# An mLSTM output gate by logarithm and exponential, and out-projections begun inside the mixers

### What is the reference?

```python
for i in range(DEPTH_2):                     # 4 layers
    mod = cond @ ada_w[i] + ada_b[i]         # modulation: shift, scale, gate
    h = x * (1 + scale[0]) + shift[0]
    y = mixer_i(h)                           # ends with  @ w_out  (1024 x 1024)
    x = layer_norm(ALPHA * x + (1 + gate[0]) * y)
    h = x * (1 + scale[1]) + shift[1]
    y = (silu(h @ w_gate) * (h @ w_up)) @ w_down
    x = layer_norm(ALPHA * x + (1 + gate[1]) * y)
# inside the mLSTM mixer (i = 0):
o = sigmoid(h @ w_o)
y = (head_rms_norm(hs) * o) @ w_out
```

### What does the change do?

It has three parts. The mLSTM gate is no longer exp, plus one and reciprocal (the last two on VectorE) but exp(min(g, 0) - ln(1 + exp(-|g|))), with four passes on ScalarE and one on VectorE. `pace` is called no more in the four mixers or their out-projections; in feed-forwards after the first its rate is 0.6 in place of 0.5. The new `out_part` takes the first two out-projection pieces into banks of `scratch` and multiplies their k tiles 0 to 3, then 4 and 5, inside the mixer's loop; `out_project` adds 6 and 7. Beside these, the second query piece of the sliding window mixer is moved ahead of its loop, and the centering of x in the mLSTM goes from ahead of its loop into its first four steps.

```diff
+ADA_AHEAD, ADA_RATE, ADA_RATE_FFN = 7, 0.5, 0.6
...
+            def out_part(i, c, ks):
+                tag = ("mo", i, c)
+                if tag not in no:
+                    take(tag, OUT_NAMES[i], (c,))
+                    begun[c] = claim(scratch, "piece", *tag)
+                    scratch.held.append(begun[c])
+                t, bank = no[tag], begun[c]
+                w = w_tile(t)
+                for k in ks:
+                    pe.wait_ge(*at("dve_w_lo", t, 2 * k // KT))
+                    pe.wait_ge(*at("pool_lo", "y", i, k))
+                    for n in range(2):
+                        out, r = bank.ap[:, n * S:(n + 1) * S], slice(n * P, (n + 1) * P)
+                        pe.e.matmul(out, w[:, k, 0, r], y[:, k, 0, :], start=(k == 0 and n == 0), stop=False, skip_group_check=True)
+                        pe.e.matmul(out, w[:, k, 0, r], y[:, k, 1, :], start=False, stop=False, skip_group_check=True)
+                        m = pe.e.matmul(out, w[:, k, 1, r], y[:, k, 0, :], start=False, stop=(k == KT - 1), skip_group_check=True)
...
             def out_project(name, tag, idx, act, act_key, norm):
                 for c in range(4):
+                    if (*tag, c) in no:
+                        bank, second = begun[c], None
+                        out_part(tag[1], c, range(6, KT))
+                    else:
...
# mLSTM, TensorE (the gate pieces' banks are now freed by m_gate_log)
                     if 5 <= i < 9:
                         g_piece(i - 5)
+                    if i == 12:
+                        out_part(0, 0, range(4))
+                        out_part(0, 1, range(4))
                     if 7 <= i < 15 and i % 2:
                         head_square(("mlstm",), (i - 7) // 2, 2, scratch)
+                    if i == 13:
+                        out_part(0, 0, range(4, 6))
+                        out_part(0, 1, range(4, 6))
...
# sliding window: q_piece(1), q_swap(1) ahead of the loop, and
+                    if i in (18, 19):
+                        out_part(1, i - 18, range(4))
...
+                for c in range(2):
+                    out_part(1, c, range(4, 6))
# HGRN2: out_part(2, 0, range(4)) at i == 9, out_part(2, 1, range(4)) and both range(4, 6) at i == 10
# differential: out_part(3, 0 / 1, range(4)) at i == 18 / 20, both range(4, 6) at i == 21
...
# mLSTM, ScalarE
+                    if 7 <= i < 11:
+                        act.wait_ge(*at("dve_step", "m_gate_log", i - 7))
+                        act.e.activation(pair(q.g, i - 7), pair(q.g, i - 7), ACT.Exp).then_inc(*up("act_step", "m_gate", i - 7))
                     if 6 <= i < 10:
-                        evict(pair(q.g, i - 6), ("mg2", i - 6), ACT.Exp, scale=-1.0)
+                        evict(g, tag_g, ACT.Abs)
+                        act.e.activation(g, g, ACT.Exp, scale=-1.0)
+                        act.e.activation(g, g, ACT.Ln, bias=1.0)
...
# VectorE
-            def pace():
-                state["pieces"] += 1
-                while state["ada"] < len(TODO) and state["ada"] < ADA_AHEAD + ADA_RATE * state["pieces"]:
+            def pace(rate=ADA_RATE):
+                state["ada_due"] += rate
+                while state["ada"] < len(TODO) and state["ada"] < state["ada_due"]:
                     ada_step()
...
-                    dve.e.tensor_scalar(g, g, 1.0, None, ALU.add).then_inc(*up("dve_step", "m_gate_less", j))
-                    dve.e.reciprocal(g, g).then_inc(*up("dve_step", "m_gate", j))
+                        dve.e.scalar_tensor_tensor(out=g, in0=bank_of[("piece", "mg2", j)], scalar=0.0, in1=g, op0=ALU.min,
+                                                   op1=ALU.subtract).then_inc(*up("dve_step", "m_gate_log", j))
# and piece_begins(...) becomes ahead(...) in the four mixers
```

More of the change, by code:

```diff
@@ L197, in __init__ @@
     def __init__(self, banks):
-        self.banks, self.n = banks, 0
+        self.banks, self.n, self.held = banks, 0, []
     def next(self):
         self.n += 1
+        while self.banks[(self.n - 1) % len(self.banks)] in self.held:
+            self.n += 1
         return self.banks[(self.n - 1) % len(self.banks)]
 RAW, PARTS, AHEAD = 3, 3, 2
-ADA_AHEAD, ADA_RATE = 7, 0.5
+ADA_AHEAD, ADA_RATE, ADA_RATE_FFN = 7, 0.5, 0.6
 ARENA = 10760
@@ L446, in tensor_program @@
             scratch, proj = Ring(A_BANKS), Ring(B_BANKS)
-            firsts = []
+            firsts, begun = [], {}
             def claim(ring, *key):
@@ L595, in end @@
                     pass
+            def out_part(i, c, ks):
[14 more added lines that the diff above has]
+                        m = pe.e.matmul(out, w[:, k, 1, r], y[:, k, 0, :], start=False, stop=(k == KT - 1), skip_group_check=True)
+                if ks[-1] == KT - 1:
+                    m.then_inc(*up("pe_piece", *tag))
+                    scratch.held.remove(bank)
             def out_project(name, tag, idx, act, act_key, norm):
                 for c in range(4):
[L599 to L603, removed]
+                    if (*tag, c) in no:
+                        bank, second = begun[c], None
+                        out_part(tag[1], c, range(6, KT))
+                    else:
+                        take((*tag, c), name, (*idx, c))
+                        bank = claim(proj, "piece", *tag, c)
+                        second = claim(proj, "second", *tag) if c == 3 else None
+                        gemm_fm((*tag, c), bank, act, act_key, second=second)
                     norm.before(c)
@@ L941, in mlstm @@
                 m.then_inc(*up("pe_small", "x_guess"))
-                bank.freed = [("dve_step", "x_centered", KT - 1)]
+                bank.freed = [("dve_step", "x_guess")]
                 take(("mnar",), "mlstm_in_s", (0,), KT * P)
@@ L983, in g_piece @@
                 def g_piece(j):
-                    project(("mg2", j), "mlstm_in", (8 + j,), hk, ("act_out", "mg2", j))
+                    project(("mg2", j), "mlstm_in", (8 + j,), hk, ("dve_step", "m_gate_log", j))
                 def between(i):
@@ L1031, in swa @@
                 bank.freed = [("dve_step", "swap_sin", "sk")]
+                q_piece(1)
+                q_swap(1)
                 def scores(i, *banks):
@@ L1064, in between @@
                     j, n = divmod(i + 3, 4)
-                    if 1 <= j < 4 and n < 2:
+                    if 2 <= j < 4 and n < 2:
                         (q_piece, q_swap)[n](j)
+                    if i in (18, 19):
+                        out_part(1, i - 18, range(4))
                 attend(("swa",), 16, scores, lambda i: 2 * (i % 2 + 1), weights, q.pt, values, lambda i: ("act_exp", "swa", i, 1), between, 0, True)
+                for c in range(2):
+                    out_part(1, c, range(4, 6))
             def hgrn(hk):
@@ L1160, in hgrn @@
                         scores(i - 1)
+                    if i == 8:
+                        for z in range(2):
+                            A_BANKS[2 * z].freed = A_BANKS[2 * z + 1].freed = duo_freed[z]
+                    if i == 9:
+                        out_part(2, 0, range(4))
                     if 2 <= i < 10:
                         values(i - 2)
+                    if i == 10:
+                        out_part(2, 1, range(4))
                     if i >= 4 and i % 2 == 0:
                         head_square(("hgrn",), i // 2 - 2, 1, proj)
-                for z in range(2):
-                    A_BANKS[2 * z].freed = A_BANKS[2 * z + 1].freed = duo_freed[z]
+                    if i == 10:
+                        out_part(2, 0, range(4, 6))
+                        out_part(2, 1, range(4, 6))
             def diff(hk):
@@ L1209, in between @@
                         (q_piece, k_piece, v_piece)[n](j)
+                    if i in (18, 20):
+                        out_part(3, i // 2 - 9, range(4))
                     if 9 <= i < 25 and i % 4 == 1:
                         head_square(("diff",), (i - 9) // 4, 1, scratch, q.squares)
+                    if i == 21:
+                        out_part(3, 0, range(4, 6))
+                        out_part(3, 1, range(4, 6))
                 attend(("diff",), 16, scores, lambda i: i % 2 + 1, blocks_of(q.p), q.pt, values, lambda i: ("act_exp", "diff", i, 1), between, 2, True)
@@ L1627, in between @@
                         ahead("mg2", i - 5)
+                    if 7 <= i < 11:
+                        act.wait_ge(*at("dve_step", "m_gate_log", i - 7))
+                        act.e.activation(pair(q.g, i - 7), pair(q.g, i - 7), ACT.Exp).then_inc(*up("act_step", "m_gate", i - 7))
                     if 6 <= i < 10:
-                        evict(pair(q.g, i - 6), ("mg2", i - 6), ACT.Exp, scale=-1.0)
+                        g, tag_g = pair(q.g, i - 6), ("mg2", i - 6)
+                        evict(g, tag_g, ACT.Abs)
+                        act.wait_ge(*at("act_out", *tag_g))
+                        act.e.activation(g, g, ACT.Exp, scale=-1.0).then_inc(*up("act_step", "m_gate_exp", i - 6))
```

(70 more changed lines are left out.)

### Where does the old version spend its time?

How to read it: one execution, slowest core, us unless ns; L and a number is a source line. 1 busy time by engine, 2 the same in 40 slices (tenths; PEclk the granted TensorE clock), 3 DMA queues, 4 the chain that set the end, 5 groups by cost and what they waited for, 6 DMA issues and landing times.

```text
span 2495.0 us, 43892 instructions
## 1 busy us (share of the span) xinstructions
PE 2357.3 (94%) x18576; PEld 2242.9 (90%) x18576; DVE 1743.3 (70%) x2798; ACT 1206.8 (48%) x1858; POOL 372.5 (15%) x362
## 2 busy tenths in 40 slices
PE   3999989999999899998999989999999999889998
PEld 3898979999989899987999869999998999778997
DVE  5775878878757778768776677765887754675444
ACT  3454454555545464553544455444644534456433
POOL 1020120011201210010400204002002301203001
PEclk9999989999999899989999999999999999999999
DMA  7664756765657768754477434874732665322552
GB/s 290 233 238 149 282 214 253 287 254 211 213 184 253 261 229 303 271 195 152 155 301 270 186 119 166 296 267 184 276 130 102 256 221 183 119 102 102 189 185 83
DMA packets 74262, 521.58 MB, mean 209 GB/s; under 512 B 8234, under 2 KB 8398, under 8 KB 13010
## 3 DMA queue, kind: packets, MB, share of 16 engines
q1 hardware_dynamic: 74066, 518.77, 57.1%
HBM read 517.68 MB, written 1.05 MB: 208 GB/s over the span
## 4 chain that ended last, share of the span: by engine, by line
PE 83%; DVE 9%; DMA 3%; ACT 3%; POOL 1%; issue 1%; SPq 0%; POOLq 0%; DVEq 0%; ACTq 0%
PE banks_b L469 17%; PE banks_b L471 16%; PE banks_b L470 16%; PE banks_a L628 5%; PE banks_a L630 5%; PE banks_a L629 5%; PE banks_b L517 2%; PE banks_b L518 2%; PE banks_b L519 2%; DVE w L1828 2%; PE banks_b L500 2%; PE banks_b L501 1%; PE banks_b L506 1%; PE banks_a L663 1%; PE banks_a L549 1%
## 5 line engine op out<-in xcount | busy, mean ns | idle before, releaser
L1828 DVE TENSOR_TENSOR w<-raw,w 128x1024 fp32r<-128x1024 f32 (+1 forms) x716 | 836.1, 1209 | 413.3 <-ACT w L1247 413.1
L469 PE MATMUL banks_b<-h,w 128*128 128x256 f32 x3208 | 925.9, 289 | 22.2 <-POOL h L2623 9.3
L471 PE MATMUL banks_b<-h,w 128*128 128x256 f32 x3208 | 914.8, 285 | 0.0
L470 PE MATMUL banks_b<-h,w 128*128 128x256 f32 x3208 | 914.8, 285 | 0.0
L1247 ACT ACTIVATE w<-raw 128x1024 fp32r<-128x1024 f32 (+1 forms) x716 | 693.3, 1017 | 343.3 <-PE banks_a L630 102.9
L469 PEld LDWEIGHTS banks_b<-h,w 128*128 128x128 f32 x3208 | 622.8, 194 | 29.9 <-issue 16.7
L470 PEld LDWEIGHTS banks_b<-h,w 128*128 128x128 f32 x3208 | 623.1, 194 | 3.0 <-issue 2.9
L471 PEld LDWEIGHTS banks_b<-h,w 128*128 128x128 f32 x3208 | 622.6, 194 | 0.0
L1849 DVE CUSTOM_DVE_ANT_0 raw<-raw,c_rows 128x1024 f32<-128x1024 f32 x272 | 359.5, 1358 | 15.1 <-POOL x L2651 8.7
L628 PE MATMUL banks_a<-y,w 128*128 128x256 f32 x1056 | 299.9, 284 | 0.4 <-DVE w L1828 0.4
L630 PE MATMUL banks_a<-y,w 128*128 128x256 f32 x1056 | 298.9, 283 | 0.0
(11 more groups left out here) (374 smaller groups left out, 3247.0 us busy)
## 6 DMA issues: line engine op xcount, KB each, us to landing
raw<-in_ada_w SPq DMA_DIRECT2D x96, 1024.0 KB, 5.0
raw<-in_ffn_in SPq DMA_DIRECT2D x88, 1024.0 KB, 5.0
raw<-in_w_up SPq DMA_DIRECT2D x44, 1024.0 KB, 5.0
raw<-in_ffn_out SPq DMA_DIRECT2D x44, 1024.0 KB, 4.9
raw<-in_w_in SPq DMA_DIRECT2D x40, 1024.0 KB, 4.9
raw<-in_w_ada SPq DMA_DIRECT2D x40, 1024.0 KB, 4.9
raw<-in_w_mg SPq DMA_DIRECT2D x24, 1024.0 KB, 5.0
raw<-in_w_down SPq DMA_DIRECT2D x22, 1024.0 KB, 4.9
```

What stands on the lines that cost most here:

```text
L469: pe.e.matmul(out, w[:, k, 0, c], act[:, k0 + k, 0, :], start=(k == 0), stop=False)
L470: pe.e.matmul(out, w[:, k, 0, c], act[:, k0 + k, 1, :], start=False, stop=False)
L471: m = pe.e.matmul(out, w[:, k, 1, c], act[:, k0 + k, 0, :], start=False, stop=(k == kts - 1))
L1828: dve.e.tensor_tensor(lo, raw, hi.bitcast(F32), ALU.subtract).then_inc(*up("dve_w_lo", t, z))
```

### What were the times without the change?

| | |
|---|---|
| median of 3 runs | 2498.66 us (2495.6 to 2501.48) |
| the profiled execution: its time, its span | 2496.87 us, 2495.0 us |
| granted TensorE clock, mean | 0.977 |
| busy: PE, PEld, DVE | 2357.3, 2242.9, 1743.3 us |
| busy: ACT, POOL | 1206.8, 372.5 us |
| chain that ended last: PE, DVE, DMA, ACT | 83%, 9%, 3%, 3% |
| DMA | 521.58 MB, 209 GB/s |

### What did the forecast say?

TensorE was taken to bound the feed-forwards, VectorE and the engine-to-engine chain the mixers. Terms of 8 + 2 + 4 + 4 + 17 = 35 us, less some 3 us because savings do not all add, gave 2466 us, range 2446 to 2486.

### What happened to the run time?

Run time went down by 0.84%.

| | before | changed |
|---|---|---|
| median | 2497.13 us (2492.96 to 2501.48, 4 runs) | 2477.27 us (2475.8 to 2478.71, 4 runs) |
| the profiled execution: its time, its span | 2496.87, 2495.0 us | 2477.9, 2476.1 us |
| granted TensorE clock, mean | 0.977 | 0.983 |
| busy: PE, DVE, ACT | 2357.3, 1743.3, 1206.8 us | 2348.1, 1739.1, 1214.4 us |

The ratio is 0.9916, with a 95% interval of 0.9904 to 0.9927. The change made the kernel 20 us faster, where some 32 us was forecast. The measured time lies inside the forecast range of 2446 to 2486 us.

The account below looks back on a forecast made before the run.

Parts of the forecast that it names:

- The mLSTM by gate and steps: In the mLSTM mixer, dropping four VectorE reciprocals of 3.35 us and the modulation steps was to win 8 us.
- The steps that left the swa and hgrn mixers: Modulation steps leaving these two mixers were to win perhaps 2 us in the swa and 4 us in the hgrn.
- The earlier query piece: In the swa mixer, the earlier second query piece was to take most of a 5.4 us wait, say 4 us.
- The early parts: Out-projection matmuls moved ahead of the last tiles: 5 us mLSTM, 4 swa, 3 hgrn, 5 diff, 17 us together.
- The denser steps in the feed-forwards: Modulation at 0.6 adds about three steps, 7 us of VectorE, to a feed-forward with 35 us free: nothing lost.
- The forecast's path to the other side: Parts delay head squares, denser modulation starves rounding in five feed-forwards: near 2515 us; chance of slower 0.04.

### Why the forecast had the side right and the size too high

The main cause of the measured 20 us is VectorE's relief in the mixers, by the modulation steps that moved to the feed-forwards and by the gate without a reciprocal. With the old pacing of the steps put back alone the kernel took 2487.3 us against 2477.3 us, half of the gain lost; with the old gate put back alone it took 2482.7 us, and with the sliding window mixer's second query piece back in its loop 2484.4 us. The mLSTM stage alone gave 15.6 us: putting the old gate back lengthened it by 6.7 us, and putting the old pacing back lengthened it by 6.9 us. The out-projection parts, on which half the forecast rested, gave about 1 us: without them the kernel took 2478.4 us. From the spread of the executions, each of these differences of whole kernels is uncertain by 5 to 6 us, an estimate.

That the time still fell into the range of 2446 to 2486 us is owed in part to errors that cancel: the parts gave some 16 us less than forecast and the feed-forwards lost 5.9 us where no loss was forecast, while the mLSTM stage, forecast at 13 us with its parts, gave 15.6 us.

- **The mLSTM by gate and steps, forecast at 8 us.** Right in mechanism, too small. The four reciprocals of 3.35 us became four instructions of 0.69 us on VectorE, and the three added passes on ScalarE cost about 0.6 us each. These were not quite free: VectorE stood idle for 4.3 us until they were done, and TensorE waited 2.4 us for the last gate instruction; with the old gate it waited 2.0 us at that place for another one. The term left out TensorE's clock. At 0.5 to 0.68 of full in the old tail, where TensorE was busy for 4.66 of 10 us and then 0.32 of 5, it came back to 1.00: the stage's granted clock rose from 0.88 to 0.97, while the time in which TensorE was not busy fell by only 7.2 of the 15.6 us. The largest waits of TensorE there, 8.9 us for head squares, fell to 1.1 us. The forecast had no term for the moved centering of x: the wait for VectorE at that place fell from 3.4 us to 0.7 and 0.6 us, and the first gate piece was reached 3 to 4.6 us sooner in every kernel with the centering moved. It was not tried alone, and the shares of gate, steps and centering need not add up.
- **The steps that left the swa and hgrn mixers, forecast at 2 and 4 us.** With the old pacing back the swa (sliding window) stage was 1.1 us shorter, no more than it varies by, and the hgrn stage 6.9 us longer. The first gave nothing. The second gave about what was forecast: 2.4 us less waiting for rounded weights at its start and 2.5 us less for the next norm's pair sums, a wait that the early parts had opened; the other 2 us go with the clock, and this stage varies by more than that with unchanged code.
- **The earlier query piece, forecast at 4 us.** Right: put back into the loop it cost 3.3 us in its stage.
- **The early parts, forecast at 17 us in four mixers. This is the step that failed.** The forecast took 72 matmuls moved in each mixer, subtracted 18 that the old order already ran ahead of its wait (the trace of the mLSTM has 21), and called the rest, 6.5 us a mixer, an upper bound, of which it then took most. The low matmul counts in the tails were read as room for them. But work moved forward on TensorE gains only the time in which TensorE would have stood still, and the profile before gave that: the four out-projections waited for `y` for 5.2 us in all, 0.6 us of it in the swa mixer. The other waits within reach were those for head squares, 8.9 us in the mLSTM, and most of these went with the gate, the steps and the centering: without the parts 2.6 us of them are left. What the parts filled (4.7 us of waits for head squares in all mixers) came back as a new wait: with the first two pieces nearly done in advance, the sums of the following norm no longer hide behind matmuls, and TensorE waits 5.7 us for them. In the four mixers TensorE was not busy for 39.9 us without the parts and 39.6 us with them. The order on the queue was not the reason: with all parts behind the last head square the kernel took 2478.5 us, and the mLSTM and diff stages kept their lengths, with 1.7 us of waits for the sums but 5.6 us for head squares.
- **The denser steps in the feed-forwards, forecast at no cost since VectorE had 35 us free.** They cost 1.6 us in feed-forward 3 and 4.3 us in feed-forward 4. The count was too low as well: about three more steps and 7 us of VectorE were forecast for a feed-forward, and feed-forwards 2, 3 and 4 got 3, 4 and 11 more, the last with 49.4 us of steps in place of 19.0, since the steps that left the mixers had to be done there. But the number did no harm. The forecast went by the mean of the stage, where VectorE has room, and not at its start. There GpSimd still writes x for the norm, and the steps stood close together: two within the first three pieces of feed-forward 4, three within the first four of feed-forward 3. With VectorE busy throughout, the eight writes at the start of feed-forward 4 took 16.6 us in place of 10.4, the first gated tile came late, TensorE waited 2.6 us for it, and its clock then fell to the lower level for some 3 us. With no step in the first two rounds and as many in all, the writes took 8.4 us and both feed-forwards 199.2 us again. The whole kernel did not gain by that (2478.9 us). In its profiled execution the hgrn stage ran a stretch at the lower clock and took 4.1 us more; why, and where the other executions lost it, is open.

The Trainium skill, "SBUF — State Buffer", section "Who interferes with whom", says that a VectorE instruction with two SBUF inputs contends with a GpSimd instruction that reads SBUF. The traces agree: one write of x took 0.55 us at the shortest and 3.7 us at the longest, and the eight took the longer the more rounding and modulation instructions (128x1024), which have two such inputs, ran beside them: 8.4, 10.4, 14.5 and 16.6 us with 4, 6, 10 and 12 of these, or about 1 us more for each.

The forecast's path to the other side was named: parts holding up head squares, and denser steps starving the rounding. The first happened (a 5.3 us wait of ScalarE), but taking it away gave nothing back; the second cost time through GpSimd, not through the rounding.

### What carries over to other kernels?

Bound a gain from moving work forward by the waits that it can fill, read from the rows of the instructions that waited, and not by the amount of work moved or by a window's low instruction count. Leave out the waits that another part of the same change takes away. Then look for what the moved work was hiding. Where an engine's load is shifted to a stage with room on average, look at the first few us of that stage, where another engine may share its access or its turn.

### What did the runs show of the hardware that was not expected?

- TensorE's clock multiplied a relief on another engine: in the mLSTM 7.2 us less standing still went with 15.6 us less time.
- The same waits can meet the lower clock in one run and not in the next: the hgrn stage took 192.8 us at 0.98 and 196.9 us at 0.97 with waits of TensorE that differ by at most 0.1 us.
- GpSimd's eight 128x256 writes took 8.4, 10.4, 14.5 and 16.6 us, with 4, 6, 10 and 12 two-input instructions of VectorE beside them.
